# Gate/up bias products as pairs of 64-row products in two row groups

## Chip, cores and metric

One Trainium2 chip, one of its cores. The metric is the device time of one execution in microseconds; a comparison goes by the median of several executions.

## What is computed

One layer of a hybrid decoder for 512 prompt tokens and 32 sample tokens: an input projection, windowed attention, a short convolution and attention over a memory, an output projection, then a mixture of 32 experts of which each token takes four. The experts take most of the time, and the change lies there. For the tokens of one expert:

```python
h = xb @ w_gate_up[e] + b_gate_up[e]
gate = jnp.minimum(h[:, 0::2], SWIGLU_LIMIT)
up = jnp.clip(h[:, 1::2], -SWIGLU_LIMIT, SWIGLU_LIMIT)
glu = gate * jax.nn.sigmoid(gate * SWIGLU_ALPHA)
return ((up + 1.0) * glu) @ w_down[e] + b_down[e]
```

`b_gate_up[e]` is a row of 2048 numbers that is added to every token's row. All inputs are fp32.

## The kernel before, in words

**Precision.** Every operand of an expert's products is split into a high part (rounded to fp32r, a form that TensorE takes in one pass) and a low part (the rest). A product is then three: high by high, low by high, high by low (`products`, L2268). ScalarE makes the high part of the weights (L1026), VectorE the low part (L1608).

**Tiling.** An expert has up to 104 slots for tokens (`CAP`). Its gate and up weights come in eight half chunks `t` = 0 to 7, its down weights in `t` = 8 to 11; a half chunk of gate/up is 12 matmuls of 128 rows by 104 columns that stream 512 columns (L2270 to L2272). The results of gate and up lie in PSUM banks 0 to 3, two half chunks to a bank: bank 0 gate and bank 1 up of the first 512 hidden columns, banks 2 and 3 the same of the second 512. The down products go to banks 4 and 5, transposes to banks 6 and 7 and, for the next expert's tokens, to banks 0 and 1 (`x_rows`, L2254).

**Order on TensorE.** `period(n, k)` (L2335) is one expert and is written out by hand. It does `t` = 2 to 7, then `t` = 8 and 9, then `t` = 0 and 1 of the next expert, then `t` = 10 and 11. There are 32 of them; the first eight and the last four stand outside the loop.

**The bias.** `bias_r` holds for all 32 experts the high bias rows in partitions 0 to 31 and the low ones in 32 to 63; partitions 64 to 127 are zeros in the gate and up columns. `pick_r` holds for one expert a one in partitions e and 32 + e and zeros elsewhere. One product of the two (L2283) starts each of the four banks: it is issued where `t` is even, ahead of the half chunk's wait for its low weights. So an expert has four such products, 128 in all, each of 128 rows by 104 columns and 512 streamed columns. The rows are loaded by ScalarE's queue early on (L809, three loads), rounded by ScalarE (L927, L928), and the rest formed by VectorE (L1458, L1460), in the attention part. GpSimd writes the zeros at the start (L574, L576) and each expert's `pick_r` (L644).

**The down bias** is another thing: `bias_term` (L2320) multiplies it with the gates of all tokens, five tiles of tokens, in the first four periods, for four of the tiles into banks 3 and 7. ScalarE copies the result out (`bias_evict`, L1143) as part of its own order: after the high part of the fifth half chunk (`high_part`, L1026). TensorE waits for that copy (`bias_row`, L2348) before it starts bank 3 anew, which it does with the half chunk `t` = 6, the fifth of the period.

Of the kernel before, what the change touches and what calls it, by code (L numbers as in the profile page):

```python
# [22 lines left out]
F32 = mybir.dt.float32  # L23
F32R = mybir.dt.float32r
# [88 lines left out]
def build(nc, x_prompt, x_sample, mem_prompt, cache_win_k, cache_win_v, win_kT, mem_kT, cache_mem_v,  # L113
# [4 lines left out]
    with ctx:  # L118
# [8 lines left out]
        def sb(name, w, dt=F32):  # L127
            return ctx.enter_context(nc.sbuf_tensor(name, [P, w], dt))
# [3 lines left out]
        def sem(name):  # L132
            if name not in sems:
                sems[name] = ctx.enter_context(nc.semaphore(name))
            return sems[name]
# [11 lines left out]
        area_r = sb("area_r", 8192 + 13 * NT, F32R)  # L147
        cst = sb("cst", _C["sbias"][0])
        vecs = sb("vecs", 70)
        bias_r = sb("bias_r", 3 * D, F32R)  # L150
        pick_r = sb("pick_r", 2 * CAP, F32R)
        wr_t = sb("wr", KD * NE)
        brt = sb("brt", NE)
# [15 lines left out]
        def view(t, off, shape):  # L169
            n = int(np.prod(shape))  # L170
            names = " ".join(f"d{i}" for i in range(len(shape)))
            ap = t[:, off:off + n]
            if len(shape) == 1:
                return ap
            return ap.rearrange(f"p ({names}) -> p {names}", **{f"d{i}": s for i, s in enumerate(shape)})
# [13 lines left out]
        mkv = view(ring, 7936, [2, 512])  # L189
        sbias = view(ring, 8960, [2, 160])  # L190
        xT0 = view(ring, 9280, [KD, NT])
        bias_raw = view(ring, 13632, [3 * D])
        kcT = view(ring, 13632, [NB, P])
        vc = view(ring, 14656, [NB, P])
        qbd = view(ring, 16704, [NB, 2, 16])
# [101 lines left out]
        def bias_bank(j, half):  # L297

            return banks[((4, 5) if j == 0 else (3, 7))[half]]
# [270 lines left out]
        def _(pool):  # L570
            pool.wait_ge(sem("ld_cst"), 16)
            mh = c_("mhalf")

            nc.gpsimd.memset(bias_r[2 * NE:P, :].bitcast(F32), 0.0).then_inc(sem("pad_rows"), 1)  # L574
            pool.wait_ge(sem("pad_rows"), 1)
            nc.gpsimd.memset(pick_r[2 * NE:P, :].bitcast(F32), 0.0).then_inc(sem("pad_rows"), 1)  # L576
            pool.wait_ge(sem("pad_rows"), 2)

            for r in range(7):
                n = row_tile(r)[1]  # L580
                pool.wait_ge(sem("ms_ready"), r + 1)
# [59 lines left out]
            def pick_rows(n, k):  # L641

                wait(pool, "w_used", (n - 2) * HALVES + 9)
                nc.gpsimd.tensor_copy(pick_r[0:2 * NE, (k % 2) * CAP:(k % 2 + 1) * CAP],  # L644
                                      ptab[0:2 * NE, bass.ds(n, 1)].broadcast_to([2 * NE, CAP])).then_inc(sem("pick_ready"), 1)
                pool.wait_ge(sem("pick_ready"), n + 1)

            pick_rows(0, 0)
# [140 lines left out]
        def _(ac):  # L789
# [15 lines left out]
                nc.scalar.activation(mkv[:, m, :], banks[4 + m][:, :], ACT.Copy, scale=rs7[:, m:m + 1]).then_inc(sem("mkv_ready"), 1)  # L805

            mem_out(0)
            for g in range(3):
                ac.dma_start(bias_raw[g * NE:(g + 1) * NE], biases).then_inc(sem("ld_b"), 16)  # L809
            ac.dma_start(sbias, const_dram[:, _C["sbias"][0]:NCONST].rearrange("p (r k) -> p r k", r=2)).then_inc(sem("ld_sb"), 16)  # L810

            mem_out(1)
# [109 lines left out]

            for t in (8, 0, 1, 2, 3):
                z_odd(t)
            ac.wait_ge(sem("ld_b"), 48)
            ac.wait_ge(sem("pad_rows"), 1)
            nc.scalar.copy(bias_r[0:2 * NE, :], bias_raw[0:2 * NE])  # L927
            nc.scalar.copy(bias_r[2 * NE:3 * NE, 2 * D:3 * D], bias_raw[2 * NE:3 * NE, 2 * D:3 * D]).then_inc(sem("bias_high"), 1)  # L928
            softmax_exp(0, 0)
            z_odd(13)  # L930
            softmax_exp(0, 1)
# [246 lines left out]
        def _(dv):  # L1178
# [270 lines left out]
            for j in range(NTT):  # L1449
# [5 lines left out]
            gain(1)  # L1455
            z_even(13)
            dv.wait_ge(sem("bias_high"), 1)
            v.tensor_tensor(bias_r[2 * NE:3 * NE, 2 * D:3 * D], bias_raw[2 * NE:3 * NE, 2 * D:3 * D],  # L1458
                            bias_r[2 * NE:3 * NE, 2 * D:3 * D], ALU.subtract)
            v.tensor_tensor(bias_r[NE:2 * NE, 0:2 * D], bias_raw[NE:2 * NE, 0:2 * D], bias_r[NE:2 * NE, 0:2 * D],  # L1460
                            ALU.subtract).then_inc(sem("bias_low"), 1)
            q_diagonals()
            z_even(6)
            dv.wait_ge(sem("vk_pe"), 2)
# [357 lines left out]
        def _(pe):  # L1822
# [448 lines left out]
                mm(bank, low, wh, start=False, stop=False)  # L2271
                return mm(bank, high, wl, start=False, stop=stop)  # L2272

            def pick(k):
                return pick_r[:, (k % 2) * CAP:(k % 2 + 1) * CAP]

            def gate_up(n, i, last, k):

                t = half_at(i, last)[1]
                q = t // 2  # L2280
                bank = banks[q][0:CAP, :]
                if t % 2 == 0:
                    mm(bank, pick(k), bias_r[:, q * 512:(q + 1) * 512], start=True, stop=False)  # L2283
                pe.wait_ge(sem("w_low"), place(n, i) + 1)
                wh, wl = split(high_w(i), 4), split(low_w(t), 4)
                for c in range(4):
                    kk = (t % 2) * 4 + c
                    ins = products(bank, xH[:, kk, :], xL[:, kk, :], wh[:, c, :], wl[:, c, :], kk == KD - 1)
                ins.then_inc(sem("w_used"), 1)
# [25 lines left out]
            def bias_term(j):  # L2315

                n = ROWS[j]
                pe.wait_ge(sem("gate3T_ready"), 1)
                for half in range(2):
                    mm(bias_bank(j, half)[0:n, :], gate3T[:, j, 0:n], bias_r[:, 2 * D + half * 512:2 * D + (half + 1) * 512],  # L2320
                       start=True, stop=True).then_inc(sem("bias_pe"), 1)

            def head(m):
# [11 lines left out]
            def period(n, k, last=False, table=False, bare=False, overflow=False):  # L2335

                early = n if isinstance(n, int) and n < UB else None
                if early == 0:
                    bias_term(0)
                if early is not None:  # L2340
                    bias_term(early + 1)
                gate_up(n, 0, last, k)
                gate_up(n, 1, last, k)
                wait(pe, "glu_made", n * 2)
                gate_up(n, 2, last, k)
                gate_up(n, 3, last, k)
                if early is not None:
                    pe.wait_ge(sem("bias_row"), 2 * early + 4)  # L2348
                gate_up(n, 4, last, k)
                act_rows(n, 0, overflow)  # L2350
                gate_up(n, 5, last, k)
                if not last:
                    x_rows(n + 1, k + 1)
                wait(pe, "yrow_ready", n * 2)
                down(n, 6, last)
                down(n, 7, last, middle=last)
                if not last:
                    pe.wait_ge(sem("x_low"), n * 2 + 4)
                    pe.wait_ge(sem("pick_ready"), n + 2)
                    gate_up(n, 8, last, k + 1)  # L2360
                    act_rows(n, 1)
                    gate_up(n, 9, last, k + 1)
                    if not (table or bare):
                        info(n + 2, k)
                down(n, 8 if last else 10, last)
                down(n, 9 if last else 11, last)

            pe.wait_ge(sem("pad_rows"), 2)
            pe.wait_ge(sem("hot_ready"), 1)
            for j in range(NTT):  # L2370
                last = mm(banks[6][0:CAP, 416:418], hot[:, 0, j, :], rv_all[:, 0, j, 0:2], start=(j == 0), stop=(j == NTT - 1))
# [29 lines left out]
def laid_out(x):  # L2401

    cols = lambda a: a.reshape(-1, P).T
    heads = lambda a: a.reshape(2, 4, HD, -1).transpose(1, 0, 2, 3).reshape(512, -1)
    w_in, w_out, g_mix = x["w_in"][0], x["w_out"][0], x["g_mix_out"][0]
    return {
        "x_prompt": x["x_prompt"], "x_sample": x["x_sample"], "mem_prompt": x["mem_prompt"],
        "cache_win_k": x["cache_win_k"], "cache_win_v": x["cache_win_v"],
        "win_kT": x["cache_win_k"][0].transpose(2, 3, 0, 1).reshape(P, NB, WIN),
        "mem_kT": x["cache_mem_k"][0].transpose(2, 3, 0, 1).reshape(2, P, NB, NMEM).transpose(1, 0, 2, 3),  # L2410
        "cache_mem_v": x["cache_mem_v"],
        "vectors": np.concatenate([cols(x["g_attn_norm"]), cols(x["g_mem_norm"]),
                                   cols(np.concatenate([heads(g_mix[:512, None])[:, 0], g_mix[512:]])),
                                   cols(x["conv_w"]), cols(x["state_conv"]), cols(x["g_ffn_norm"])], axis=1),
        "w_in": np.concatenate([heads(w_in.T[:512]).T, w_in[:, 512:]], axis=1)[:, W_COLS].reshape(KD, P, 7, 256).transpose(2, 1, 0, 3).reshape(7, P, KD * 256),
        "attn_sinks": x["attn_sinks"], "w_mem_kv": x["w_mem_kv"],
        "w_out": np.concatenate([heads(w_out[:512]), w_out[512:]], axis=0),
        "g_ffn": x["g_ffn_norm"], "w_router": x["w_router"], "b_router": x["b_router"],

        "w_gate_up": x["w_gate_up"].reshape(NE, KD, P, 2, 512, 2).transpose(0, 3, 5, 2, 1, 4).reshape(NE * 4, P, CHW),  # L2420
        "w_down": x["w_down"].reshape(NE, 2, 4, P, D).transpose(0, 1, 3, 2, 4).reshape(NE * 2, P, CHW),
        "biases": np.concatenate([x["b_gate_up"].reshape(NE, 2, 512, 2).transpose(0, 1, 3, 2).reshape(NE, 2 * D),
                                  x["b_down"].reshape(NE, D)], axis=1),
        "g_final": x["g_final"],
    }

# [21 lines left out]
```

## Time and profile before

| | |
|---|---|
| median of 3 executions | 1429.21 us (1427.97 to 1429.27) |
| span of the profiled execution, first to last instruction | 1427.3 us |
| TensorE matmul busy | 1404.2 us, 98% |
| VectorE busy | 1185.9 us, 83% |
| ScalarE busy | 991.8 us, 69% |
| GpSimd busy | 399.0 us, 28% |

The profile is of one execution; its span leaves out what lies around the program, and the median is 1.9 us more. A matmul's end in it is modelled: matmuls overlap in the records, so what one costs in a stream is read from the distance between the starts of two, not from its duration. The steady part, in which one expert follows another, runs from about 265 to 1396 us.

### The profile page before, as it was taken

How to read it: one execution, taken by the hardware profiler on the slowest of the kernel's cores; microseconds unless marked ns; L12 is line 12 of the kernel's file. 1: busy time of each engine (PE TensorE's matmuls, PEld its weight loads, DVE VectorE, ACT ScalarE, POOL GpSimd, SP SyncE). 2: the span in 40 equal slices, each digit the busy share in tenths (PEclk: the TensorE clock that was granted, in tenths of full speed). 3: DMA queues.
4: the chain of work that ended last, by engine and by line, in shares of the span. 5: the costliest groups of instructions: out<-in, count | busy, mean ns of one | idle time of the engine just before them, and what ended most of it. 6: DMA issues, size and time to landing. Idle time of an engine off the chain costs nothing.

```text
span 1427.3 us, 18390 instructions
## 1 busy us (share of the span) xinstructions
PE 1404.2 (98%) x6675; PEld 1021.3 (72%) x6675; DVE 1185.9 (83%) x1081; ACT 991.8 (69%) x954; POOL 399.0 (28%) x231
## 2 busy tenths in 40 slices
PE   9999999999999999999999999999999999999995
PEld 6876754777777777777777777777777777777773
DVE  3164455899999999999999999999999999999996
ACT  3134422777777777777777777777777777777774
POOL 2012121443555664222222222222222222222203
PEclk9999999899999999999999999999999999999998
DMA  9640065599999999999999999999999999999984
GB/s 367 206 152 16 35 229 217 193 382 355 375 383 372 362 358 353 369 379 384 372 376 367 365 374 358 372 368 366 368 372 366 379 365 362 374 368 372 367 302 147
DMA packets 52260, 461.94 MB, mean 324 GB/s; under 512 B 11369, under 2 KB 15435, under 8 KB 26489
## 3 DMA queue, kind: packets, MB, share of 16 engines
q1 hardware_dynamic: 39641, 437.77, 79.3%
q0 software_dynamic: 10624, 20.42, 6.6%
q10 hardware_dynamic: 1936, 2.99, 0.7%
q8 instruction: 34, 0.56, 0.2%
q14 instruction: 25, 0.20, 0.0%
HBM read 447.41 MB, written 24.31 MB: 331 GB/s over the span
## 4 chain that ended last, share of the span: by engine, by line
PE 94%; DVE 2%; DMA 1%; issue 1%; POOL 1%; ACT 1%; POOLq 0%; SPq 0%; DVEq 0%; ACTq 0%
PE psum L2270 25%; PE psum L2271 25%; PE psum L2272 24%; PE psum L1879 7%; PE psum L2040 4%; PE psum L2283 2%; PE psum L2254 2%; PE psum L2265 2%; PE psum L1849 1%; DMA ring<-in_w_mem_kv 1%; POOL small L761 0%; ACT ring L836 0%; DMA area<-hn_tbl,idx_i 0%; PE psum L1950 0%; PE psum L1974 0%
## 5 line engine op out<-in xcount | busy, mean ns | idle before, releaser
L1608 DVE TENSOR_TENSOR low<-raw,high 128x2048 fp32r<-128x2048 f32 x384 | 865.4, 2284 | 43.3 <-ACT high L1026 42.4
L1026 ACT CAST high<-raw 128x2048 fp32r<-128x2048 f32 x384 | 725.1, 1913 | 91.3 <-PE psum L2272 88.6
L2270 PE MATMUL psum<-high,area_r 128*104 128x512 f32 x1536 | 610.4, 397 | 0.9 <-DVE area_r L1677 0.9
L2271 PE MATMUL psum<-high,area_r 128*104 128x512 f32 x1536 | 603.3, 393 | 0.0
L2272 PE MATMUL psum<-low,area_r 128*104 128x512 f32 x1536 | 602.6, 392 | 0.0
L2272 PEld LDWEIGHTS psum<-low,area_r 128*104 128x104 f32 x1536 | 257.6, 168 | 97.1
L2270 PEld LDWEIGHTS psum<-high,area_r 128*104 128x104 f32 x1536 | 257.8, 168 | 91.7 <-DVE area_r L1677 1.3
L2271 PEld LDWEIGHTS psum<-high,area_r 128*104 128x104 f32 x1536 | 258.2, 168 | 90.3
L679 POOL DMA_INDIRECT area<-hn_tbl,idx_i x32 | 158.4, 4949 | 95.0 <-DVE idx_i L1575 72.3
L644 POOL CAST pick_r<-area 64x104 fp32r (+1 forms) x33 | 30.4, 921 | 460.8 <-PE psum L2272 460.6
L692 POOL DMA_INDIRECT y_tbl<-area,idx_i x31 | 61.7, 1991 | 222.4 <-ACT area L1036 199.7
L1879 PE MATMUL psum<-ring 128*128 128x272 f32 x448 | 106.3, 394 | 0.0
L1879 PEld LDWEIGHTS psum<-ring 128*128 128x128 f32 x448 | 83.7, 190 | 17.9 <-issue 1.6
L1052 ACT CAST area_r<-psum 128x416 fp32r<-128x416 f32 x64 | 32.4, 507 | 89.9 <-PE psum L2265 89.9
L1042 ACT ACTIVATE area<-psum,cst 104x512 f32<-104x512 f32 x64 | 44.1, 690 | 35.8 <-PE psum L2272 35.8
L1677 DVE TENSOR_TENSOR area_r<-psum,area_r 128x416 fp32r<-128x416 f32 x64 | 37.9, 591 | 29.5 <-ACT area_r L1052 28.3
L591 POOL TENSOR_TENSOR ring<-ring,small 128x512 f32<-128x512 f32 (+2 forms) x18 | 24.2, 1359 | 125.6 <-DVE small L1272 125.6
L2040 PE MATMUL psum<-area 128*128 128x512 f32 x128 | 58.7, 600 | 0.0
L1036 ACT ACTIVATE area<-psum,area 104x512 f32<-104x512 f32 x62 | 39.3, 686 | 27.7 <-PE psum L2272 27.7
L1683 DVE TENSOR_SCALAR area<-psum 104x512 f32<-104x512 f32 x64 | 44.0, 687 | 12.8 <-PE psum L2272 12.8
L2283 PE MATMUL psum<-bias_r,pick_r 128*104 128x512 f32 x128 | 50.7, 396 | 0.7 <-DVE area_r L1672 0.7
L1048 ACT ACTIVATE area<-area,cst 104x512 f32<-104x512 f32 x64 | 47.0, 735 | 2.7
(261 smaller groups left out, 901.7 us busy)
## 6 DMA issues: line engine op xcount, KB each, us to landing
raw<-in_w_gate_up SPq DMA_DIRECT2D x128, 2048.0 KB, 10.8
raw<-in_w_down SPq DMA_DIRECT2D x64, 2048.0 KB, 10.4
ring<-in_w_in SPq DMA_DIRECT2D x7, 1024.0 KB, 21.1
area<-in_w_out SPq DMA_DIRECT2D x1, 4096.0 KB, 30.4
ring<-in_w_mem_kv SPq DMA_DIRECT2D x2, 1024.0 KB, 9.4
area<-in_x_prompt SPq DMA_DIRECT2D x4, 512.0 KB, 11.7
ring<-in_mem_kT SPq DMA_DIRECT2D x1, 2048.0 KB, 10.1
ring<-in_cache_mem_v SPq DMA_DIRECT2D x1, 2048.0 KB, 8.3
```

What stands on the lines that cost most here:

```text
L679: nc.gpsimd.indirect_dma_start(xg[0:CAP, k % 2, :], None, hn_tbl[:, :], bass.IndirectOffsetOnAxis(ap=idx_i[0:CAP, k % UB:k % UB + 1].bitca ...
L692: nc.gpsimd.indirect_dma_start(y_tbl[:, :], bass.IndirectOffsetOnAxis(ap=idx_i[0:CAP, (k - 1) % UB:(k - 1) % UB + 1].bitcast(U32), axis=0) ...
L1026: nc.scalar.copy(high_w(i), raw_w(t)).then_inc(sem("w_high"), 1)
L1042: nc.scalar.activation(gt[0:CAP, fh, :], banks[2 * fh][0:CAP, :], ACT.Relu, bias=limit[0:CAP], scale=-1.0).then_inc(sem("over_ready"), 1)
L1048: nc.scalar.activation(sg[0:CAP, fh, :], gt[0:CAP, fh, :], ACT.Sigmoid, bias=alimit[0:CAP], scale=-ALPHA).then_inc(sem("sig_ready"), 1)
L1608: v.tensor_tensor(low_w(t), raw_w(t), high_w(i), ALU.subtract).then_inc(sem("w_low"), 1)
L1879: last = mm(banks[6 + half][:, 0:HALF], wi[i // 2][:, k, (i % 2) * P:(i % 2 + 1) * P], xT0[:, k, half * HALF:(half + 1) * HALF], start=(k ...
L2040: last = mm(bank[0:n, :], zT[:, t, j * P:j * P + n], wo[:, t, half * 512:(half + 1) * 512], start=(t == tiles[0]), stop=(t == tiles[-1]))
L2270: mm(bank, high, wh, start=start, stop=False)
L2271: mm(bank, low, wh, start=False, stop=False)
L2272: return mm(bank, high, wl, start=False, stop=stop)
L2283: mm(bank, pick(k), bias_r[:, q * 512:(q + 1) * 512], start=True, stop=False)
```

## The change

The bias rows are laid out so that one partition range serves one bank of a pair: gate rows (high, low) in partitions 0 to 63, up rows (high, low) in partitions 64 to 127, in the same 1024 columns; `pick_r` holds the ones in all four groups of 32 partitions. The two products that start a pair of banks (0 and 1, or 2 and 3) are issued one behind the other, with 64 rows each, ahead of the first half chunk of the pair. So there are again 128 products, in 64 pairs. The product for bank 1 is issued one half of the period earlier than before, that for bank 3 two half chunks earlier, and the wait for `bias_row` moves with it. The zero fills go, three loads of the rows become one, two roundings one, two subtractions three.

```diff
-        bias_r = sb("bias_r", 3 * D, F32R)
+        bias_r = sb("bias_r", 2 * D, F32R)
...
-            nc.gpsimd.memset(bias_r[2 * NE:P, :].bitcast(F32), 0.0).then_inc(sem("pad_rows"), 1)
-            pool.wait_ge(sem("pad_rows"), 1)
-            nc.gpsimd.memset(pick_r[2 * NE:P, :].bitcast(F32), 0.0).then_inc(sem("pad_rows"), 1)
-            pool.wait_ge(sem("pad_rows"), 2)
...
-                nc.gpsimd.tensor_copy(pick_r[0:2 * NE, (k % 2) * CAP:(k % 2 + 1) * CAP],
-                                      ptab[0:2 * NE, bass.ds(n, 1)].broadcast_to([2 * NE, CAP])).then_inc(sem("pick_ready"), 1)
+                nc.gpsimd.tensor_copy(pick_r[:, (k % 2) * CAP:(k % 2 + 1) * CAP],
+                                      ptab[:, bass.ds(n, 1)].broadcast_to([P, CAP])).then_inc(sem("pick_ready"), 1)
...
-            for g in range(3):
-                ac.dma_start(bias_raw[g * NE:(g + 1) * NE], biases).then_inc(sem("ld_b"), 16)
+            ac.dma_start(bias_raw, biases).then_inc(sem("ld_b"), 16)
...
-            nc.scalar.copy(bias_r[0:2 * NE, :], bias_raw[0:2 * NE])
-            nc.scalar.copy(bias_r[2 * NE:3 * NE, 2 * D:3 * D], bias_raw[2 * NE:3 * NE, 2 * D:3 * D]).then_inc(sem("bias_high"), 1)
+            nc.scalar.copy(bias_r[:, :], bias_raw).then_inc(sem("bias_high"), 1)
...
+            for g, cols in ((1, slice(0, D)), (3, slice(0, D)), (2, slice(D, 2 * D))):
+                rows = slice(g * NE, (g + 1) * NE)
+                last = v.tensor_tensor(bias_r[rows, cols], bias_raw[rows, cols], bias_r[rows, cols], ALU.subtract)
+            last.then_inc(sem("bias_low"), 1)
...
+            def gate_up_bias(pair, k):
+
+                for x in range(2):
+                    rows = slice(x * 2 * NE, (x + 1) * 2 * NE)
+                    mm(banks[2 * pair + x][0:CAP, :], pick_r[rows, (k % 2) * CAP:(k % 2 + 1) * CAP],
+                       bias_r[rows, pair * 512:(pair + 1) * 512], start=True, stop=False)
...
-                if t % 2 == 0:
-                    mm(bank, pick(k), bias_r[:, q * 512:(q + 1) * 512], start=True, stop=False)
+                if t % 4 == 0:
+                    gate_up_bias(t // 4, k)
...
                 wait(pe, "glu_made", n * 2)
+                if early is not None:
+                    pe.wait_ge(sem("bias_row"), 2 * early + 4)
                 gate_up(n, 2, last, k)
                 gate_up(n, 3, last, k)
-                if early is not None:
-                    pe.wait_ge(sem("bias_row"), 2 * early + 4)
                 gate_up(n, 4, last, k)
```

## Rows read from the trace of the kernel before

**Rows 1.** The page's first part: busy us (share of the span) x instructions.

```profile
PE 1404.2 (98%) x6675; PEld 1021.3 (72%) x6675; DVE 1185.9 (83%) x1081; ACT 991.8 (69%) x954; POOL 399.0 (28%) x231
```

**Rows 2.** Stretch 420 to 1396: length, PE, PEld, DVE, ACT, POOL, clock, DMA share, GB/s.

```profile
420.00:1396.00 976.00, 976.00 (x4510) 718.44 (x4509) 894.68 (x613) 764.43 (x602) 270.62 (x147) 1.00 0.97 366
```

**Rows 3.** The chain that ended last, by engine.

```profile
PE 94%; DVE 2%; DMA 1%; issue 1%; POOL 1%; ACT 1%; POOLq 0%; SPq 0%; DVEq 0%; ACTq 0%
```

**Rows 4.** All waits of PE from 264 to 1390: total us, times, longest.

```profile
PE psum L2283 <- DVE area_r L1672: 0.7, 1, 0.7
```

**Rows 5.** Groups by line, the bias products: x count, busy us, mean ns.

```profile
L2283 PE MATMUL psum<-bias_r,pick_r 128*104 128x512 f32 x128 | 50.7, 396 | 0.7 <-DVE area_r L1672 0.7
```

**Rows 6.** Timeline of PE in the steady part: start us, length us, line, operation.

```profile
559.72 0.39 PE L2270 MATMUL psum<-high,area_r 128*104 128x512 f32 x1
...
562.50 0.39 PE L2283 MATMUL psum<-bias_r,pick_r 128*104 128x512 f32 x1
562.73 0.40 PE L2270 MATMUL psum<-high,area_r 128*104 128x512 f32 x1
...
576.84 0.40 PE L2272 MATMUL psum<-low,area_r 128*104 128x512 f32 x1
```

**Rows 7.** Timeline of PE, narrow windows over one visit to 64-row products.

```profile
82.64 0.39 PE L1879 MATMUL psum<-ring 128*128 128x272 f32 x1
82.96 0.49 PE L1894 MATMUL psum<-area 64*128 64x256 f32 x2
...
83.28 0.38 PE L1894 MATMUL psum<-area 64*128 64x256 f32 x2
...
84.58 0.38 PE L1894 MATMUL psum<-area 64*128 64x256 f32 x2
...
84.89 0.33 PE L1950 MATMUL psum<-cst,ring 128*128 128x128 f32 x1
```

**Rows 8.** The chain in order of time, projections behind that visit: start us, us, what.

```profile
85.98 3.67 PE psum L1879 x16
```

**Rows 9.** Timeline of PE: behind another such visit, and at the first bias product.

```profile
67.33 0.50 PE L1879 MATMUL psum<-ring 128*128 128x272 f32 x1
...
67.66 0.39 PE L1879 MATMUL psum<-ring 128*128 128x272 f32 x1
...
264.96 0.48 PE L2283 MATMUL psum<-bias_r,pick_r 128*104 128x512 f32 x1 [0.75 <-DVE area_r L1672]
265.28 0.39 PE L2270 MATMUL psum<-high,area_r 128*104 128x512 f32 x1
```

**Rows 10.** Timeline of PE: products of few columns, in fp32 and in fp32r.

```profile
89.26 0.39 PE L1879 MATMUL psum<-ring 128*128 128x272 f32 x1
89.58 0.65 PE L1974 MATMUL psum<-ring 128*64 128x512 f32 x2
...
381.32 0.39 PE L2272 MATMUL psum<-low,area_r 128*104 128x512 f32 x1
381.55 0.62 PE L2320 MATMUL psum<-bias_r,area_r 128*32 128x512 f32 x2
```

**Rows 11.** Timeline of the second period: the down bias copied out, bank 2 started.

```profile
313.89 1.07 ACT L1143 COPY area<-psum 128x512 f32<-128x512 f32 x2
...
314.56 0.39 PE L2283 MATMUL psum<-bias_r,pick_r 128*104 128x512 f32 x1
```

**Rows 12.** Timeline of the attention part: the bias rows made, and later idle time.

```profile
66.08 2.75 ACT L927 CAST bias_r<-ring 64x3072 fp32r<-64x3072 f32 x1
...
73.99 2.28 DVE L1460 TENSOR_TENSOR bias_r<-ring,bias_r 32x2048 fp32r<-32x2048 f32 x1
74.97 0.39 ACT L823 COPY ring<-psum 128x272 f32<-128x272 f32 x1 [2.12 <-PE psum L1879]
...
78.63 0.44 DVE L1232 COPY area<-psum 128x272 f32<-128x272 f32 x1 [1.48 <-PE psum L1879]
```

More of the change, by code:

```diff
@@ L191, in build @@
         xT0 = view(ring, 9280, [KD, NT])
-        bias_raw = view(ring, 13632, [3 * D])
+        bias_raw = view(ring, 13632, [2 * D])
         kcT = view(ring, 13632, [NB, P])
@@ L924, in _ @@
                 z_odd(t)
-            ac.wait_ge(sem("ld_b"), 48)
-            ac.wait_ge(sem("pad_rows"), 1)
-            nc.scalar.copy(bias_r[0:2 * NE, :], bias_raw[0:2 * NE])
-            nc.scalar.copy(bias_r[2 * NE:3 * NE, 2 * D:3 * D], bias_raw[2 * NE:3 * NE, 2 * D:3 * D]).then_inc(sem("bias_high"), 1)
+            ac.wait_ge(sem("ld_b"), 16)
+            nc.scalar.copy(bias_r[:, :], bias_raw).then_inc(sem("bias_high"), 1)
             softmax_exp(0, 0)
@@ L1457, in _ @@
             dv.wait_ge(sem("bias_high"), 1)
[L1458 to L1461, printed above, removed]
+            for g, cols in ((1, slice(0, D)), (3, slice(0, D)), (2, slice(D, 2 * D))):
+                rows = slice(g * NE, (g + 1) * NE)
+                last = v.tensor_tensor(bias_r[rows, cols], bias_raw[rows, cols], bias_r[rows, cols], ALU.subtract)
+            last.then_inc(sem("bias_low"), 1)
             q_diagonals()
@@ L2272, in products @@
                 return mm(bank, high, wl, start=False, stop=stop)
-            def pick(k):
-                return pick_r[:, (k % 2) * CAP:(k % 2 + 1) * CAP]
+            def gate_up_bias(pair, k):
[3 more added lines that the diff above has]
+                       bias_r[rows, pair * 512:(pair + 1) * 512], start=True, stop=False)
             def gate_up(n, i, last, k):
@@ L2319, in bias_term @@
                 for half in range(2):
-                    mm(bias_bank(j, half)[0:n, :], gate3T[:, j, 0:n], bias_r[:, 2 * D + half * 512:2 * D + (half + 1) * 512],
+                    mm(bias_bank(j, half)[0:n, :], gate3T[:, j, 0:n], bias_r[:, D + half * 512:D + (half + 1) * 512],
                        start=True, stop=True).then_inc(sem("bias_pe"), 1)
@@ L2366, in period @@
                 down(n, 9 if last else 11, last)
-            pe.wait_ge(sem("pad_rows"), 2)
             pe.wait_ge(sem("hot_ready"), 1)
@@ L2421, in laid_out @@
         "w_down": x["w_down"].reshape(NE, 2, 4, P, D).transpose(0, 1, 3, 2, 4).reshape(NE * 2, P, CHW),
-        "biases": np.concatenate([x["b_gate_up"].reshape(NE, 2, 512, 2).transpose(0, 1, 3, 2).reshape(NE, 2 * D),
-                                  x["b_down"].reshape(NE, D)], axis=1),
+        "biases": np.concatenate([np.concatenate([x["b_gate_up"].reshape(NE, 2, 512, 2)[:, :, :, g // 2].reshape(NE, D), x["b_down"].reshape(NE, D)], axis=1)
+                                  for g in range(4)], axis=0),
         "g_final": x["g_final"],
```

## The prediction

> **What bounds the kernel now.** I read the page's busy shares first [rows 1]: TensorE is busy in 98% of the span, VectorE in 83%, ScalarE in 69%. A busy TensorE alone proves little, because matmul ends are modelled. So I went on to the chain of waits [rows 3], of which TensorE holds 94%, and to the waits of TensorE itself in the experts' part [rows 4]: one, of 0.7 us, in 1126 us. Nothing else makes it wait there. The steady stretch says how near the others are [rows 2]: VectorE is busy 894.68 of 976.00 us, 92%, and the DMA engines 0.97. So a nanosecond more on TensorE in an expert's period is a nanosecond more in the time; one less is given back only as far as VectorE and the DMA allow, some 3% of the stretch.
>
> What a matmul costs in the stream comes from starts. From the first to the last row of [rows 6] lie six half chunks of 12 products and three bias products, 75 starts, so 74 steps in 17.12 us: 0.231 us a step. The bias product at 562.50 takes such a step too, as the next starts at 562.73. The mean of 396 ns in the groups [rows 5] is the modelled length and no price. All 128 bias products cost 128 x 0.231 = 29.6 us, a pair 0.463 us.
>
> **The change, part by part.**
>
> **Two products at once.** Attention scores already run as 64-row products in two row groups with different banks, eight visits of this kind in the trace, and one of them stands in [rows 7]. Two instructions together last 0.38 us, and from the pair at 83.28 to the one at 84.58 are six steps of a pair, 0.217 us each. So two row groups do run side by side, and a pair in a stream of pairs costs about one product.
>
> **Going in and out.** But these pairs will not stand in a stream of pairs: each stands alone between 128-row products, and [rows 7] and [rows 9] price the borders. Going in: the last 128-row product starts at 82.64 and the first pair at 82.96, 0.32 us, where 128-row products of this line follow each other in 3.67 / 16 = 0.229 us [rows 8]. That is 0.09 us in which the array empties. The first pair then takes 0.32 us to the second at 83.28 where later pairs take 0.217: 0.10 us, the load of its weights, which elsewhere hides behind the product before. Going out: 84.58 to 84.89 is 0.31 us for a slot of 0.217, 0.09 us again; and the first 128-row product behind a visit takes 0.33 us to the next (67.33 to 67.66) where 0.229 is normal, 0.10 us again for the load. Loads of 104 columns are a little shorter than these of 128: the first bias product, which has nothing to hide behind, takes 0.32 us to the next for a step of 0.231, so 0.09 [rows 9].
>
> The sum for a lone pair is 0.231 + 0.09 + 0.09 + 0.09 + 0.09 = 0.59 us, against 0.463 before. With 0.217 for the slot it is 0.58. I take 0.12 us more for each pair, 64 x 0.12 = 7.7 us more in all. Its bounds: if both loads hide behind the products around them (no row shows that at a border), a pair is 0.217 + 0.18 = 0.40 us and the change gives 4.2 us back; with loads of 0.10 and a slot of 0.24 it is 0.62 and costs 10 us. All visits agree with each other to a hundredth, so I stay with the middle. What is not shown is an fp32r product of 64 rows; every 64-row product of the trace is fp32.
>
> A rule of the Trainium skill speaks for the opposite. The page "TensorE: Matmul & The Clock Gate", section "Measured speedup vs the span model", has packed tiles span one matmul and about 4 ns for each further tile. By that a pair costs 0.235 us and the change saves 14.6 us; the pairs inside a visit agree with it, the borders of the visit do not. The page "TensorEngine Tiling (Array Packing)", section "Key Properties", says that changing the tiling mode drains TensorE; the 0.09 us at each border of [rows 7] agrees.
>
> **The wait for the down bias.** In the first four periods the wait for `bias_row` now stands ahead of the third half chunk instead of the fifth. ScalarE's two copies start at 313.89 and end at 314.96, while TensorE reaches that place at 314.56 [rows 11]: 0.40 us. All matmuls of the period are queued behind the wait, and through them everybody else. ScalarE starts these copies behind the high part of the fifth half chunk, which waits for a half chunk's end, so the order stays when TensorE slips. Four periods make 1.6 us; 4 x 0.09 of it passes while the array would empty anyway, so 1.3 us. From below it is zero, if ScalarE has the copies done by then; from above 1.8 us, with some hundredths for each release.
>
> **Attention part and start.** ScalarE loses a rounding of 2.75 us and a smaller one and gains one of 128x2048, VectorE has three subtractions of 1024 columns instead of one of 2048 and one of 1024, about a tenth more. Behind them ScalarE idles 2.12 us and VectorE 1.48 us, both for TensorE [rows 12], which is in its chain there; a gain or loss under that is hidden. The two zero fills of GpSimd at the start, the one load instead of three and `pick_r` on 128 partitions (the same columns) I take at nothing: none has TensorE behind it [rows 3, 4]. Were the cover gone, 1 us either way.
>
> **Sum.** 7.7 + 1.3 = 9.0 us. The profiled span would go from 1427.3 to 1436.3 us, and the median, 1.9 us above the span, from 1429.2 to 1438.2.
>
> **The rivals.**
>
> **Free borders (faster).** If the array passes from 128-row to 64-row fp32r products without emptying and with loads hidden, a pair costs 0.24 us and saves 0.22: 64 x 0.22 = 14.1 us, less 1.6 for the wait, so 1416.7. VectorE's and the DMA's room allows it [rows 2]. The span rule above gives the same. It speaks for it that the gain inside a visit is real, and against it that every border in the trace costs 0.18 to 0.20 us. It decides from the point at which both borders together fall under 0.21 us; then the change gains.
>
> **No second mode (no change).** fp32r may not be grouped at all. A product of fp32 with 64 columns empties the array, 89.26 to 89.58; one of fp32r with 32 columns follows in 0.23 us, 381.32 to 381.55, as if nothing were divided [rows 10]. If rows go the same way, a pair costs 2 x 0.231 as before, and the wait alone is left: 1429.2 + 1.6 = 1430.8. In the Trainium skill, "PSUM — Partial Sum Buffer", section "The four PSUM rules", float32r matmuls are said to force the whole column group; the row at 381.55 agrees, and it is columns of which the rule speaks.
>
> **Divided but one after the other (much slower).** The borders are paid and the second product starts only when the first has streamed: 0.22 us more for each pair, 64 x 0.34 + 1.3 = 23 us, 1452. Against it stand all pairs of the visits.
>
> **How the numbers follow.** Forecast 0.74, no second mode 0.12, free borders 0.08, one after the other 0.06. The predicted time is the forecast's, 1438.2 us. Its own bounds, without hidden loads, are 1434 to 1442; the range goes down to 1430.5 for the case without a second mode and leaves out the other two and what is left of the forecast's ends, under 2 in 10. What a measurement of this kernel can tell from no change is about 0.2%, 2.9 us. Faster: 0.08. Same: 0.12 and 0.02 of the forecast, 0.14. Slower: 0.72 + 0.06 = 0.78.
>
> **What would show it.** Right: in the timeline of the steady part 0.32 us from the last product to the pair, the two of a pair within 0.01 us of each other, about 0.4 us from the pair to the next product and 0.32 us from that to the one behind it, at 64 places; in the first four periods a wait of some 0.4 us of TensorE on ScalarE L1143's copy; no new wait elsewhere. Wrong: the product behind the pair starting after 0.24 us with its weights loaded already (free borders), the two of a pair 0.23 us apart without gaps (no second mode) or with them (one after the other).

## The result, and the profile after

| | before | after |
|---|---|---|
| median | 1429.24 us (4 executions, 1427.97 to 1431.97) | 1440.19 us (4 executions, 1439.94 to 1440.68) |
| span of the profiled execution | 1427.3 us | 1438.2 us |

The ratio is 1.0073, with a 95% interval of 1.0059 to 1.0087: slower by 0.7%. Timed once more in five further executions, against 15 of the kernel before, the changed kernel gave 1440.60 us and 1.0072 (1.0058 to 1.0085). The forecast was 1438.2 us, in a range from 1430.5 to 1442.

In the new kernel a half chunk's three products are L2262 to L2264, the bias products L2270, the token transposes L2246, the copy of the down bias L1135. The busy shares, which answer to [rows 1], say almost nothing:

```profile
PE 1413.3 (98%) x6675; PEld 1006.2 (70%) x6675; DVE 1185.7 (82%) x1082; ACT 992.5 (69%) x953; POOL 391.9 (27%) x229
```

The waits of TensorE in the experts' part, from 264 to 1400 us (total, times, longest), which answer to [rows 4], show one new wait, the moved one, four times. The other is the one that the kernel before has too:

```profile
PE psum L2270 <- ACT area L1135: 1.4, 4, 0.4
PE psum L2270 <- DVE area_r L1664: 0.7, 1, 0.7
```

The timeline of TensorE around one pair in the steady part (start us, length us), which answers to [rows 6] and [rows 7]:

```profile
608.57 0.39 PE L2263 MATMUL psum<-high,area_r 128*104 128x512 f32 x1
608.80 0.39 PE L2264 MATMUL psum<-low,area_r 128*104 128x512 f32 x1
609.12 0.47 PE L2270 MATMUL psum<-bias_r,pick_r 64*104 64x512 f32 x2
609.52 0.48 PE L2262 MATMUL psum<-high,area_r 128*104 128x512 f32 x1
609.84 0.39 PE L2263 MATMUL psum<-high,area_r 128*104 128x512 f32 x1
610.07 0.39 PE L2264 MATMUL psum<-low,area_r 128*104 128x512 f32 x1
```

Read the distances between the starts. From 608.57 to 608.80 is a plain step, 0.23 us. From the last product to the pair it is 0.32: the array empties. Both products of the pair lie within 0.47 us, the modelled length of one that waits for its own weights: they run side by side. From the pair to the next product it is 0.40, from that to the one behind it 0.32, and then 0.23 again. A pair takes 0.32 + 0.40 + 0.32 - 2 x 0.23 = 0.58 us where two 128-row products took 0.463. Of the 64 pairs, all but the first and the four that wait have the 0.32 ahead, and all but the first have the 0.40 and the 0.32 behind.

The weight loads (PEld) show what is no longer hidden. In the kernel before, the bias product's weights are loaded one step ahead of it, for the product at 562.50 [rows 6]:

```profile
562.27 0.17 PEld L2283 LDWEIGHTS psum<-bias_r,pick_r 128*104 128x104 f32 x1
```

In the new one the two loads start only with the pair itself, 0.32 us behind the start of the last product, and the load for the next product only with that product:

```profile
609.12 0.17 PEld L2270 LDWEIGHTS psum<-bias_r,pick_r 64*104 64x104 f32 x2 [0.37 <-issue]
609.52 0.17 PEld L2262 LDWEIGHTS psum<-high,area_r 128*104 128x104 f32 x1 [0.24 <-DVE low L1600]
```

The steady part itself gives that without any rounding. The transposes for the next expert's tokens come once in a period; their first start for expert 4 and for expert 31 are 27 periods apart. In the timelines of TensorE, before:

```profile
399.67 0.52 PE L2254 MATMUL psum<-cst,area 104*128 104x104 f32 x4
...
1362.97 0.43 PE L2254 MATMUL psum<-cst,area 104*128 104x104 f32 x3
```

and after:

```profile
403.53 0.61 PE L2246 MATMUL psum<-cst,area 104*128 104x104 f32 x5
...
1373.35 0.43 PE L2246 MATMUL psum<-cst,area 104*128 104x104 f32 x3
```

That is 963.30 / 27 = 35.68 us a period before and 969.82 / 27 = 35.92 after: 0.24 us for each expert, 0.12 for each pair. Two further profiles of each kernel gave the same 963.30 and 969.83. Below, "a period" is this number for each kernel.

### The profile page after: what moved, and what is told of

Its sections match the earlier page's. It is cut to its first block, busy times and chain, and to the rows that moved or that the text cites. A ratio compares the mean times of both kernels' runs of the same rounds, so it can differ in the third digit from the quotient of the medians.

```text
span 1438.2 us, 18382 instructions
## 1 busy us (share of the span) xinstructions
PE 1413.3 (98%) x6675; PEld 1006.2 (70%) x6675; DVE 1185.7 (82%) x1082; ACT 992.5 (69%) x953; POOL 391.9 (27%) x229
## 4 chain that ended last, share of the span: by engine, by line
PE 93%; DVE 2%; issue 2%; ACT 1%; DMA 1%; POOL 1%; POOLq 0%; SPq 0%; ACTq 0%; DVEq 0%
PE psum L2262 25%; PE psum L2264 24%; PE psum L2263 24%; PE psum L1871 7%; PE psum L2032 4%; PE psum L2270 2%; PE psum L2246 2%; PE psum L2257 2%; PE psum L1841 1%; DMA ring<-in_w_mem_kv 1%; POOL small L756 0%; ACT ring L830 0%; DMA area<-hn_tbl,idx_i 0%; PE psum L1942 0%; PE psum L1966 0%
## 5 line engine op out<-in xcount | busy, mean ns | idle before, releaser
L2262 PE MATMUL psum<-high,area_r 128*104 128x512 f32 x1536 | 615.7, 401 | 0.9 <-DVE area_r L1669 0.9
L2264 PE MATMUL psum<-low,area_r 128*104 128x512 f32 x1536 | 604.0, 393 | 0.0
L2262 PEld LDWEIGHTS psum<-high,area_r 128*104 128x104 f32 x1536 | 257.9, 168 | 103.5 <-issue 10.5
L2264 PEld LDWEIGHTS psum<-low,area_r 128*104 128x104 f32 x1536 | 257.9, 168 | 96.7
L639 POOL CAST pick_r<-area 128x104 fp32r (+1 forms) x33 | 30.1, 912 | 455.0 <-PE psum L2264 449.0
L687 POOL DMA_INDIRECT y_tbl<-area,idx_i x31 | 65.3, 2106 | 234.5 <-ACT area L1028 210.7
L658 POOL DMA_INDIRECT slot_tbl<-wr,us x20 | 45.2, 2260 | 6.1 <-issue 6.1
```

The lines of the kernel that those rows point to most:

```text
L658: nc.gpsimd.indirect_dma_start(slot_tbl[:, :], bass.IndirectOffsetOnAxis(ap=slot_i[0:n, i:i + 1].bitcast(U32), axis=0), slot_row[0:n, i, : ...
L687: nc.gpsimd.indirect_dma_start(y_tbl[:, :], bass.IndirectOffsetOnAxis(ap=idx_i[0:CAP, (k - 1) % UB:(k - 1) % UB + 1].bitcast(U32), axis=0) ...
L2262: mm(bank, high, wh, start=start, stop=False)
```

## Experiments

Two theories stood against each other at first. **Borders**: what costs is the passage from 128-row to 64-row products and back, whatever is between. **Order**: what costs is that banks 1 and 3 are started earlier and the wait moves with them. A third, that two row groups do not stream side by side, was to be told apart as well.

### The order alone, 128 rows

```diff
-                if t % 2 == 0:
-                    mm(bank, pick(k), bias_r[:, q * 512:(q + 1) * 512], start=True, stop=False)
+                if t % 4 == 0:
+                    for x in range(2):
+                        mm(banks[q + x][0:CAP, :], pick(k), bias_r[:, (q + x) * 512:(q + x + 1) * 512], start=True, stop=False)
...
+                if early is not None:
+                    pe.wait_ge(sem("bias_row"), 2 * early + 4)
                 gate_up(n, 2, last, k)
                 gate_up(n, 3, last, k)
-                if early is not None:
-                    pe.wait_ge(sem("bias_row"), 2 * early + 4)
```

> The kernel before with one part of the change alone: the two bias products of a pair of banks are issued one behind the other ahead of the pair's first half chunk, and the wait for the down bias moves with them, but they keep 128 rows, the layout and the zeros. Theory of the borders (what costs is going from 128-row to 64-row products and back, 0.36 us a visit): no visit is left, so only the moved wait is paid, 1.6 us: 1429.2 + 1.6 = 1431. Theory of the order (starting banks 1 and 3 earlier is what costs): about as slow as the changed kernel, 1438 to 1440.

Measured: 1432.16 us, ratio 1.0017 (1.0008 to 1.0026), 2.4 us over the kernel before. The period is 35.69 us, 0.01 more than before. The wait of TensorE from 264 to 1400 us is the one that was expected:

```profile
PE psum L2284 <- ACT area L1143: 1.4, 4, 0.4
```

The order is not what costs in the steady part, although the product for bank 1 moves by four of a period's twelve half chunks, a third of it and not the half that stands ahead of the prediction. The moved wait is there, and between 128-row products it costs a little more than its 0.4 us: the three periods from expert 1 to expert 4 take 111.41 us against 109.75 before, 0.55 us each.

### 64 rows, but both products in one row group

```diff
-                if t % 2 == 0:
-                    mm(bank, pick(k), bias_r[:, q * 512:(q + 1) * 512], start=True, stop=False)
+                if t % 4 == 0:
+                    for x in range(2):
+                        mm(banks[q + x][0:CAP, :], pick_r[0:2 * NE, (k % 2) * CAP:(k % 2 + 1) * CAP],
+                           bias_r[0:2 * NE, (q + x) * 512:(q + x + 1) * 512], start=True, stop=False)
...
```

The wait for `bias_row` moves as in the run with the order alone.

> As the kernel with the order alone, but both products of a pair have 64 rows and lie in the same row group, partitions 0 to 63. Theory of the borders: the visit is paid as in the changed kernel, and the two products follow each other, 0.23 us more for each pair: 1440.2 + 64 x 0.231 = 1455. If two row groups never ran side by side in the changed kernel, nothing is lost by one row group: 1440.

Measured: 1453.00 us, ratio 1.0163 (1.0146 to 1.0180). The period is 36.38 us, 0.46 more than in the changed kernel, 0.23 for each pair: just one product. In the timeline of TensorE the two now last 0.71 us together, and the next product starts 0.63 us behind the first instead of 0.40:

```profile
611.06 0.39 PE L2272 MATMUL psum<-low,area_r 128*104 128x512 f32 x1
611.38 0.71 PE L2284 MATMUL psum<-bias_r,pick_r 64*104 64x512 f32 x2
612.01 0.48 PE L2270 MATMUL psum<-high,area_r 128*104 128x512 f32 x1
612.33 0.39 PE L2271 MATMUL psum<-high,area_r 128*104 128x512 f32 x1
```

So the two row groups of the changed kernel do save a whole product. What eats the saving stands around the pair: 0.32 before it and 0.32 behind it, here too.

### Each 64-row product alone

```diff
-                if t % 4 == 0:
-                    gate_up_bias(t // 4, k)
+                if t % 2 == 0:
+                    gate_up_bias(q // 2, q % 2, k)
```

with the wait at its old place and one product in each call.

> The changed kernel with its layout, but each 64-row product alone at its old place, ahead of its own half chunk, and the wait for the down bias at its old place: 128 visits of one product. Theory of the borders: 0.36 us more for each product than the 128-row one, 128 x 0.36 = 46 us: 1429.2 + 46 = 1475. If the price lies in the pairing or in the order: about 1429. If only the streamed columns count: 1429 too.

Measured: 1475.01 us, ratio 1.0317 (1.0300 to 1.0335). The period is 37.05 us, 1.37 more than before, and a period has four visits: 0.34 us each. The timeline of TensorE has the same distances around a single product as around a pair, 0.32, 0.40, 0.31:

```profile
610.78 0.39 PE L2264 MATMUL psum<-low,area_r 128*104 128x512 f32 x1
611.10 0.47 PE L2270 MATMUL psum<-bias_r,pick_r 64*104 64x512 f32 x1
611.50 0.47 PE L2262 MATMUL psum<-high,area_r 128*104 128x512 f32 x1
611.81 0.40 PE L2263 MATMUL psum<-high,area_r 128*104 128x512 f32 x1
```

A visit costs the same whether it holds one product or two. This prices the border by itself, without any gain beside it.

### The down bias copied out earlier

```diff
+                    if isinstance(n, int) and n < UB and (i == 1 or i == 0 == n):
+                        bias_evict(n + i)
                     if not last or i + 3 < 10:
                         high_part(n, i + 3, last)
-                    if isinstance(n, int) and n < UB and (i == 1 or i == 0 == n):
-                        bias_evict(n + i)
```

> The changed kernel with one thing more: in the first four periods ScalarE copies the down bias out ahead of the high part of the fifth half chunk instead of behind it. If the moved wait costs what the trace shows (four waits, 1.4 us in all): 1440.2 - 1.4 = 1438.8 and no wait of TensorE on that copy. If the stall is given back later or the high part comes late instead: 1440 or more.

Measured: 1436.71 us, ratio 1.0047 (1.0032 to 1.0061), 3.7 us less than the changed kernel by the two ratios, whose intervals just touch; its executions lie between 1435.93 and 1439.37. TensorE's waits from 264 to 1400 us are empty: the stall is gone and no other took its place. The three periods from expert 1 to expert 4 take 110.40 us against 111.67 in the changed kernel and 109.75 before. Of the 1.92 us between before and after, 0.65 are left (three periods of pairs, 0.72), so the wait was 1.27 us in three periods, some 1.6 in four (the first is the shortest: from the last product to the waiting pair it is 0.66 us there and 0.74 to 0.76 in the others, against 0.32). That is less than the 3.7, and where the rest comes from is not shown: the one profile is of the slowest of the five executions, with a span of 1437.6 us, only 0.6 less than the changed kernel's.

### One visit for both pairs

```diff
-                if t % 4 == 0:
-                    gate_up_bias(t // 4, k)
+                if t == 0:
+                    gate_up_bias(0, k)
+                    if ahead:
+                        wait(pe, "glu_made", n * 2 + 2)
+                        gate_up_bias(1, k)
+                elif t == 4 and isinstance(n, int) and n < UB:
+                    gate_up_bias(1, k)
...
```

`ahead` is true for experts 4 to 31; the first four keep two visits.

> The changed kernel with both pairs of an expert in one visit, at the next expert's first half chunk, for experts 4 to 31 (behind a wait that the banks 2 and 3 are read, which the trace shows done 1.1 us earlier); experts 0 to 3 keep two visits and the moved wait, as banks 3 and 7 are still in use for the down bias there. Theory of the borders (0.35 us for each visit, whatever it holds): an expert's four products cost 2 x 0.231 + 0.35 = 0.81 us against 0.926 in the kernel before and 1.17 in the changed one; 28 x 0.35 = 9.8 us less than the changed kernel: 1430.4, and a steady period 0.11 us shorter than the kernel before, 35.57. If each pair pays for itself even inside a visit: 1440.

Measured: 1429.22 us, ratio 1.0001 (0.9992 to 1.0011); the period is 35.58 us. Halving the number of visits, for 28 of the 32 experts, gives back what the change lost. In the timeline of TensorE the second pair starts 0.32 us behind the first, and the product behind the visit 0.32 behind that (the row at 627.29 takes both pairs together, the one at 627.61 is the second):

```profile
626.97 0.40 PE L2264 MATMUL psum<-low,area_r 128*104 128x512 f32 x1
627.29 0.71 PE L2270 MATMUL psum<-bias_r,pick_r 64*104 64x512 f32 x4
...
627.61 0.40 PE L2270 MATMUL psum<-bias_r,pick_r 64*104 64x512 f32 x2
627.93 0.47 PE L2262 MATMUL psum<-high,area_r 128*104 128x512 f32 x1
628.25 0.39 PE L2263 MATMUL psum<-high,area_r 128*104 128x512 f32 x1
```

The 0.32 us between the pairs, 0.09 over a plain step, are the first pair's own load again, as from 82.96 to 83.28 in [rows 7]; it belongs to the price of the visit and is not paid on top. From 626.97 to 628.25 are 1.28 us; less two plain steps that is 0.82, two products and 0.35.

### All four banks at once, in four row groups

```diff
...
+                block = (k % UB) // 2
+                for b in (2 * pair, 2 * pair + 1):
+                    rows = slice(b * NE, (b + 1) * NE)
+                    mm(banks[b][0:CAP, :], pick_r[rows, (k % 2) * CAP:(k % 2 + 1) * CAP],
+                       bias_r[rows, block * 512:(block + 1) * 512], start=True, stop=False)
...
```

on top of the one visit and the earlier copy, with the rows laid out to match: in each 32 partitions 16 high and 16 low rows of one bank, two blocks of columns for the two halves of the experts.

> One visit for an expert with all four banks at once, in four row groups of 32 rows: 16 experts' high rows and their low rows for one bank in each group of 32 partitions, the other 16 experts in further columns; experts 0 to 3 keep two visits of two groups each; the down bias is copied out ahead of the high part, so that the moved wait costs nothing. The path for overfull experts, which these inputs don't take, is not adapted to this layout. Theory of the borders: an expert's products cost 0.231 + 0.35 + 0.01 = 0.59 us against 0.926 in the kernel before, a steady period 35.34; 28 x 0.336 = 9.4 us less and 4 x 0.24 = 1 us more: 1429.3 - 8.4 = 1421. If four groups don't stream side by side, or 32 rows cost more at a border: 1428 or more.

Measured: 1423.54 us (1420.58 to 1425.89), ratio 0.9964 (0.9952 to 0.9976): faster than both kernels, by 5.1 us than the one before. The period is 35.35 us, as expected. Four products take the place of one, at the same borders:

```profile
622.48 0.40 PE L2270 MATMUL psum<-low,area_r 128*104 128x512 f32 x1
622.80 0.48 PE L2277 MATMUL psum<-bias_r,pick_r 32*104 32x512 f32 x4
623.22 0.48 PE L2268 MATMUL psum<-high,area_r 128*104 128x512 f32 x1
623.53 0.40 PE L2269 MATMUL psum<-high,area_r 128*104 128x512 f32 x1
```

The steady part alone, 27 x 0.33 = 9 us, would have given 1420, near the 1421 that was expected. In the profile, 0.5 us of that are lost by the first expert's first bias product, 1.55 from there to the second period's transposes (the hand-over, below), and 0.65 in the three periods with two visits each.

### The hand-over to the experts

The profile of the changed kernel showed something the prediction had not: TensorE's granted clock, back at its upper level (2.4 GHz) at 261.7 us, fell to the lower one (1.2 GHz) again with the first expert's first products. From 266.26 to 268.40 the step is 0.43 us instead of 0.23. The table of stretches from 265 to 270 us (length; PE, PEld, DVE, ACT, POOL; mean granted clock, DMA share, GB/s) of the changed kernel, and then of the kernel before:

```profile
265.00:270.00 5.00, 4.97 (x15) 3.33 (x16) 5.00 (x3) 1.79 (x1) 0.00 (x0) 0.66 0.84 356
```

```profile
265.00:270.00 5.00, 5.00 (x22) 3.67 (x23) 5.00 (x3) 3.41 (x2) 0.00 (x0) 1.00 0.82 349
```

Ahead of it, TensorE does only short products and spare ones, whose results nothing reads, at the lower clock and waits for the first tokens' gather. Two more profiles of each kernel were taken.

> The kernel before once more, for its profile at the hand-over from the attention part to the experts (262 to 270 us), where TensorE's granted clock was at its lower level for some microseconds in every profile so far, 0.94 in the mean of that stretch in the first profile of this kernel. If the low stretch comes and goes by itself: another value than 0.94, and the time between the first matmul of the experts and the second period's token transposes (24.6 us then) moves with it. If the change brings it: 0.94 and 24.6 again.

> The changed kernel once more, timed in more rounds and with another profile at the hand-over. Steps of the prediction alone (64 pairs at 0.12 us, 1.6 us of waits): 9.3 us over the kernel before, ratio 1.0065. If the low clock at the hand-over belongs to the change: again about 11 us, ratio 1.0077, and a mean granted clock near 0.79 from 262 to 270.

> A third profile of the changed kernel, for the hand-over alone. If the low clock comes and goes by itself: a mean from 262 to 270 that differs from the other two.

> A third profile of the kernel before, for the hand-over alone. If the low clock comes and goes by itself: a mean from 262 to 270 that differs from the other two.

| kernel | TensorE's wait for the first gather, us | mean clock 265 to 270 | first bias product to second period's transposes, us |
|---|---|---|---|
| before, three profiles | 0.2, none, none | 1.00, 1.00, 1.00 | 24.96, 24.96, 24.95 |
| after, three profiles | 0.8, 3.5, none | 0.66, 0.56, 1.00 | 26.82, 27.07, 25.32 |
| order alone, 128 rows | 2.5 | 0.69 | 27.08 |
| 64 rows in one group | 0.2 | 1.00 | 25.81 |
| each 64-row product alone | none | 1.00 | 26.18 |
| down bias copied earlier | 3.5 | 0.50 | 27.30 |
| one visit for both pairs | 3.7 | 0.50 | 27.91 |
| four row groups | 0.8 | 0.66 | 26.51 |

The row of the third profile of the changed kernel, for the same stretch:

```profile
265.00:270.00 5.00, 4.74 (x21) 3.35 (x22) 5.00 (x4) 3.44 (x4) 0.00 (x0) 1.00 0.82 349
```

and of the order alone, which has no 64-row product among the experts:

```profile
265.00:270.00 5.00, 5.00 (x17) 3.43 (x17) 5.00 (x3) 2.18 (x4) 0.00 (x0) 0.69 0.69 293
```

The expectations speak of the mean clock from 262 to 270 us: 0.94, 1.00 and 0.96 before, 0.79, 0.57 and 0.87 after. But that stretch takes in some of the low clock ahead of the experts; from 265 us on the figure is of their products. (Their 24.6 us count from the product behind the first bias product, 0.32 us later.) The low clock differs from profile to profile of the changed kernel, and it comes without the borders (0.69) and stays away with them (1.00 in three profiles). So it does not belong to the 64-row products. What it costs is read between the profiles of the changed kernel: 26.82 and 27.07 us with it, 25.32 without, so 1.5 and 1.75 us. In the six profiles with the low clock, TensorE had waited 0.8 to 3.7 us for the first gather, in the six others 0.2 us or not at all. Whether that wait is why the clock fell is not shown, as no run moves the gather alone.

One thing ahead of the gather does go with the change. The last store that the gather needs, of 128 KB, takes 1.9 us from issue to landing in all five profiles with the old layout of the bias rows and 2.3 to 2.7 in all seven with a new one; in the lists of DMA issues before and after:

```profile
hn_tbl<-ring SPq DMA_DIRECT2D x1, 128.0 KB, 1.9
```

```profile
hn_tbl<-ring SPq DMA_DIRECT2D x1, 128.0 KB, 2.7
```

The first bias product starts at 264.14 to 264.96 us in those five and at 265.03 to 265.86 in those seven. Why the store takes longer is open.

## Why the prediction was right, and where a size was off

**The bound** held. In the experts' part TensorE had no new wait but the moved one, and what a visit costs in the timeline came out in the period: 0.12 us more for each pair, 0.35 with both products in one row group, 0.34 for each single product.

**Two products at once** held for fp32r too, which no row of before had shown; putting both into one group cost 0.23 us a pair. That ends the rivals "no second mode" and "divided but one after the other".

**Going in and out** held: 0.58 us for a pair, in the period 0.12 more than before, as forecast from eight visits in the attention part. Measured by itself it is 0.34 us for a lone product. "Free borders" would have needed under 0.21. The span rule of the Trainium skill ("TensorE: Matmul & The Clock Gate", section "Measured speedup vs the span model") agrees with what stands inside a visit, four products in 0.48 us; by that rule alone the change would have saved 14.6 us, and it lost ten. The rule of the Trainium skill ("TensorEngine Tiling (Array Packing)", section "Key Properties") that a change of the tiling mode drains TensorE agrees with the 0.32 us ahead of the visits.

**The wait for the down bias** was in the right place and under-sized: 1.6 us in four periods instead of 1.3. I had set 0.09 us of each against the emptying of the array, as if that passed during the wait. It does not pass unpriced: the copies end at 317.00 (315.94 + 1.06) and the pair starts only at 317.15, in the timeline of the second period after the change:

```profile
315.94 1.06 ACT L1135 COPY area<-psum 128x512 f32<-128x512 f32 x2
...
316.39 0.39 PE L2264 MATMUL psum<-low,area_r 128*104 128x512 f32 x1
...
317.15 0.48 PE L2270 MATMUL psum<-bias_r,pick_r 64*104 64x512 f32 x2 [0.37 <-ACT area L1135]
```

From the last product to the pair it is 0.76 us, 0.44 more than at a pair without a wait; the 0.15 us from the end of the copies to the pair are more than the 0.09 of the emptying.

**Attention part and start** were taken at nothing, and that is not what the profiles show. The first pair of profiles differs by only 0.07 us at the experts' first bias product (265.03 against 264.96 [rows 9]), but over three profiles of each kernel the middle ones are 265.26 and 264.61, 0.65 us apart, with the longer store at the hand-over. The prediction allowed 1 us either way here, for another reason, ScalarE and VectorE.

**The sum.** 64 x 0.12 + 1.6 = 9.3 us are shown piece by piece. The measured difference is 10.3 to 11 us. The missing 1 to 1.7 us lie mainly ahead of the second period: some 0.65 us of later start, and the low clock at the hand-over, up to 1.75 us where it comes, which had no term in the prediction. The third profile of the changed kernel, without the low clock, has a span of 1436.8 us, 9.9 over the 1426.9 of the third profile before. Whether the change has a share in the low clock is open.

## What to carry to other kernels

Products in separate row groups do run at the same time, but only inside a visit; each visit to a smaller tiling costs a fixed 0.35 us here, which is one and a half products of 512 columns. Read from the starts and the loads, half of it is emptying the array twice and half two weight loads that nothing hides. So count visits, not products: a pair saves less than it pays, four products in one visit save more, and padding with zeros to 128 rows is the better choice for one or two. Look for a stage of the same kernel that already makes the passage: its borders in the timeline priced this change to a hundredth of a microsecond before it was built.

## What was not expected

The steady part repeats to 0.01 us over 27 periods in all three profiles of either kernel, while the stretch ahead of it takes the changed kernel 25.3 us in one profile and 27.1 in another: for one gather of tokens TensorE waited 3.5 us in the second and not at all in the third. What a change does to the steady part is better read there than from the total; what it does ahead of it takes several profiles.
